# First input projection: slabs 8 to 19 in split fp32r, slabs 0 to 7 in plain float32

## The edit

The first 8 slabs (`PLAIN`) stay in float32. For slabs 8 to 19 the three engines that split weights begin at slab 8, and the operand `ax` is split once into `in_pair`: ScalarE copies its eight chunks to the high part after the squares of `mem`, VectorE subtracts for the low part ahead of its work on slab 3. The products of slabs 8 to 19 become three fp32r products each (`tile3`). The numbering of splits is shifted by the 12 new ones, so each later slab is split by the same engine as before.

```diff
@@ -68,6 +68,7 @@
 AHEAD = 3
 LEADS = ("xa0", "f0", "c", "xa1", "f1", "mix")
 LEAD = 3
+PLAIN = 8
 SLOPES_DIL = [2.0 ** (-8.0 * (h + 1) / 24) for h in range(24)]
 SLOPES_SWA = [2.0 ** (-8.0 * (h + 1) / 16) for h in range(16)]
 
@@ -187,7 +188,7 @@
     return NORMS[name] + (name != "out")
 
 
-PAIRS = {n: i for i, n in enumerate(["q0", "f0", "pw1", "q1", "f1", "win", "moe"])}
+PAIRS = {n: i for i, n in enumerate(["abin", "q0", "f0", "pw1", "q1", "f1", "win", "moe"])}
 ACCS = {n: i for i, n in enumerate(["about", "wo0", "f0", "pw2", "wo1", "f1", "brd", "brs", "wout", "moe"])}
 
 
@@ -246,18 +247,22 @@
 
 def unsplit(s):
 
+    if s < S0["gk"]:
+        return s < PLAIN
     if S0["gk"] <= s < S0["v0"]:
         return (s - S0["gk"]) % 3 == 0
-    return s < S0["gk"] or S0["about"] <= s < S0["q0"] or S0["cw"] <= s < S0["cw"] + CW
+    return S0["about"] <= s < S0["q0"] or S0["cw"] <= s < S0["cw"] + CW
 
 
 def split_no(s):
 
+    if s < S0["gk"]:
+        return s - PLAIN
     if s < S0["v0"]:
-        return s - S0["gk"] - (s - S0["gk"] + 2) // 3
+        return s - PLAIN - (s - S0["gk"] + 2) // 3
     if s < S0["about"]:
-        return s - S0["gk"] - 4
-    return s - S0["gk"] - 4 - 12 - (0 if s < S0["cw"] else CW)
+        return s - PLAIN - 4
+    return s - PLAIN - 4 - 12 - (0 if s < S0["cw"] else CW)
 
 
 def ffn0(name):
@@ -343,6 +348,7 @@
         a_pair = sb("a_pair", "ah", 0, [P, 2, KC, T], F32R)
         ah, al = a_pair[:, 0, :, :], a_pair[:, 1, :, :]
         ax = sb("x_gained", "ah", 0, [P, KC, T])
+        in_pair = sb("in_pair", "yh", 0, [P, 2, KC, T], F32R)
         m_pair = sb("m_pair", "mh", 0, [P, 2, KC, T], F32R)
         mh, ml = m_pair[:, 0, :, :], m_pair[:, 1, :, :]
         yh = sb("yh", "yh", 0, [P, 12, T], F32R)
@@ -778,7 +784,7 @@
                     wait_slab(act, At(max(n for n in range(S0["cw"]) if n % SPLIT == s.base % SPLIT)))
                 elif S0["q0"] <= s.base < S0["q0"] + SPLIT:
                     wait_slab(act, s + -(SPLIT + 12))
-                elif s.base >= S0["gk"] + SPLIT:
+                elif s.base >= PLAIN + SPLIT:
                     wait_slab(act, s + -SPLIT)
                 A.done(act.activation(wh[:, s.base % SPLIT, :], raw[:, slot_of(s.base), :], ACT.Copy), w_hi)
 
@@ -811,6 +817,10 @@
             A.done(act.activation(lam_a, cols[:, C0["a_lambda"]:C0["a_lambda"] + 8], ACT.Abs))
             A.fence()
             A.done(act.activation(lam_e, lam_a, ACT.Exp, scale=-1.0), S("decay_exp"))
+            for c in range(KC):
+                if c % 2:
+                    act.wait_ge(S("x_gained_vector"), c // 2 + 1)
+                A.done(act.activation(in_pair[:, 0, c, :], ax[:, c, :], ACT.Copy), pair_hi)
 
             def mem_hi(l, c):
 
@@ -824,7 +834,7 @@
                 A.done(act.activation(z[:, h, :], z[:, h, :], ACT.Gelu_apprx_tanh), S("gate_gelu"))
 
             for n in range(20):
-                if n + AHEAD >= 20:
+                if n + AHEAD >= PLAIN:
                     split(At(S0["abin"] + n + AHEAD))
                 if n == 5:
                     act.wait_ge(stat_full, 2)
@@ -1490,10 +1500,15 @@
                 V.done(dve.tensor_copy(dst, pw[u % 4][:, 0:T]), empty_v)
 
             for n in range(20):
-                if n + AHEAD >= 20:
+                if n + AHEAD >= PLAIN:
                     split(At(S0["abin"] + n + AHEAD))
                 if n == 1:
                     norm_spread("ab", rstd_b[:])
+                if n == 3:
+                    for c in range(KC):
+                        dve.wait_ge(pair_hi, KC * PAIRS["abin"] + c + 1)
+                        V.done(dve.tensor_tensor(in_pair[:, 1, c, :], ax[:, c, :], in_pair[:, 0, c, :].bitcast(F32),
+                                                 ALU.subtract), pair_lo)
                 if n == 6:
                     norm_diag("mem")
                 for k in ([0, 1] if n == 1 else [n] if n else []):
@@ -2537,10 +2552,19 @@
                 s, u = At(n), USE0["abin"] + n
                 if n >= 4:
                     wait_emptied(pe, u - 4)
-                wait_raw(pe, s)
+                if n < PLAIN:
+                    wait_raw(pe, s)
+                else:
+                    wait_split(pe, s)
                 for k in range(KC):
                     if n == 0:
                         pe.wait_ge(S("x_gained_vector" if k % 2 else "x_gained_scalar"), k // 2 + 1)
+                    if n == PLAIN:
+                        pe.wait_ge(pair_lo, KC * PAIRS["abin"] + k + 1)
+                    if n >= PLAIN:
+                        last = tile3(pw[u % 4][:, 0:T], s, k, in_pair[:, 0, k, :], in_pair[:, 1, k, :], k == 0,
+                                     k == KC - 1)
+                        continue
                     last = pe.matmul(pw[u % 4][:, 0:T], raw[:, slot_of(n), k * P:k * P + P], ax[:, k, :],
                                      start=(k == 0), stop=(k == KC - 1))
                     if (n, k) == (1, 3):
```

## The computation

```python
def mixer_ab(x, norm, w_in, conv_w, conv_b, w_gx, b_gx, w_ga, b_ga, lam, w_pool, b_pool, pool_scale, w_out):
    z = rms_norm(x, norm) @ w_in
    z_gate = z[..., :W_A]
    z_rec = z[..., W_A:2 * W_A]
    z_pool = z[..., 2 * W_A:]
    xr = causal_dwconv(z_rec, conv_w, conv_b)
    y_a = jax.nn.gelu(z_gate) * rg_lru(xr, w_gx, b_gx, w_ga, b_ga, lam)
    y_b = multi_scale_pool(z_pool, w_pool, b_pool, pool_scale)
    return jnp.concatenate([y_a, y_b], axis=-1) @ w_out

def cross_attn(x, mem, norm, mem_norm, wq, wk, wv, wo):
    ...
    m = rms_norm(mem, mem_norm)
    k = (m @ wk).reshape(Bn, M, XA_HEADS, XA_HD)
    ...
```

## Where the time went without the edit

| what | value |
|---|---|
| time, median of three runs | 1631.59 us |
| the profiled execution's time, its span | 1631.2 us |
| TensorE busy | 1479.6 us (91%) |
| VectorE busy | 818.7 us (50%) |
| ScalarE busy | 580.3 us (36%) |
| GpSimd busy | 464.1 us (28%) |
| L783, ScalarE, one high part of a slab, mean | 1054 ns |
| L1345, VectorE, one low part of a slab, mean | 1288 ns |
| L1228, GpSimd, one low part of a slab, mean | 2461 ns |
| L2544, first and last float32 product of `abin` start | 8.9 and 87.3 us |
| mean granted TensorE clock, 30 to 40 us / 40 to 170 us | 0.83 / 1.00 |

### Profiler output for the unedited kernel

One profiled execution on the slowest core, in us unless ns is written; L12 is line 12 of the kernel. 1 busy time (PEld: TensorE's weight loads), 2 busy tenths in 40 slices (PEclk: granted clock), 3 DMA queues, 4 the chain that ended last, 5 costly groups with the idle time before them and its releaser, 6 DMA issues.

```text
span 1631.2 us, 26744 instructions
## 1 busy us (share of the span) xinstructions
PE 1479.6 (91%) x10440; PEld 1177.9 (72%) x10440; DVE 818.7 (50%) x1595; ACT 580.3 (36%) x975; POOL 464.1 (28%) x257
## 2 busy tenths in 40 slices
PE   7999999999999999999999999999998666666687
PEld 6898988999999698989999888888963212222254
DVE  2675357777678774577676863758720000000001
ACT  2362355444453364444445333566420000000001
POOL 0322334555543243365554444222200000000000
PEclk9999999999999999999999999999998878788799
DMA  8464635555558453455562575344699999999997
GB/s 305 142 217 164 208 111 157 185 187 186 183 179 241 169 169 104 152 187 191 180 193 78 189 266 189 104 164 173 270 408 423 428 424 423 426 423 425 425 423 314
DMA packets 77668, 398.96 MB, mean 245 GB/s; under 512 B 8320, under 2 KB 11648, under 8 KB 65792
## 3 DMA queue, kind: packets, MB, share of 16 engines
q1 hardware_dynamic: 76416, 393.33, 65.5%
q10 hardware_dynamic: 1152, 4.23, 0.7%
HBM read 392.99 MB, written 1.05 MB: 242 GB/s over the span
## 4 chain that ended last, share of the span: by engine, by line
PE 65%; issue 28%; DVE 5%; ACT 1%; POOL 1%; DMA 0%; DVEq 0%; SPq 0%; POOLq 0%; ACTq 0%
PE pw L2225 13%; PE pw L2227 7%; PE acc L2218 5%; PE acc L2219 5%; PE acc L2220 5%; PE pw L2544 4%; PE pw L2218 3%; PE pw L2220 3%; PE pw L2219 3%; PE acc L2232 3%; PE acc L2404 1%; PE pw L2314 1%; PE pw L2363 1%; PE pw L2365 1%; PE pw L2364 1%
## 5 line engine op out<-in xcount | busy, mean ns | idle before, releaser
L1228 POOL TENSOR_TENSOR wl<-raw,wh 128x1024 fp32r<-128x1024 f32 x157 | 386.3, 2461 | 579.5 <-ACT wh L783 576.4
L783 ACT ACTIVATE wh<-raw 128x1024 fp32r<-128x1024 f32 x314 | 329.5, 1054 | 265.8 <-PE pw L2227 92.0
L2225 PE MATMUL pw<-a_pair,wh 128*128 128x512 f32 x952 | 339.0, 399 | 4.7 <-POOL wl L1228 2.6
L2227 PE MATMUL pw<-a_pair,wl 128*128 128x256 f32 x952 | 267.3, 281 | 0.0
L1345 DVE TENSOR_TENSOR wl<-raw,wh 128x1024 fp32r<-128x1024 f32 x157 | 202.1, 1288 | 89.1 <-ACT wh L783 88.9
L2225 PEld LDWEIGHTS pw<-a_pair,wh 128*128 128x128 f32 x952 | 179.0, 188 | 47.6 <-DVE cf L1681 5.7
L2218 PE MATMUL acc<-yh,wh 128*128 128x256 f32 x672 | 192.1, 286 | 0.5 <-DVE wl L1345 0.5
L2219 PE MATMUL acc<-yh,wl 128*128 128x256 f32 x672 | 190.1, 283 | 0.0
L2220 PE MATMUL acc<-yl,wh 128*128 128x256 f32 x672 | 190.0, 283 | 0.0
L2227 PEld LDWEIGHTS pw<-a_pair,wl 128*128 128x128 f32 x952 | 179.9, 189 | 0.0
L1239 POOL TENSOR_TENSOR small<-small 128x2 f32<-128x2 f32 x12 | 12.1, 1007 | 506.4 <-DVE small L2202 440.5
(11 more groups left out here) (375 smaller groups left out, 2664.0 us busy)
## 6 DMA issues: line engine op xcount, KB each, us to landing
raw<-in_stream SPq DMA_DIRECT2D x356, 512.0 KB, 3.5
raw<-in_experts SPq DMA_DIRECT2D x27, 2048.0 KB, 40.5
ring_w<-in_experts SPq DMA_DIRECT2D x18, 2048.0 KB, 33.3
ring_y<-in_experts SPq DMA_DIRECT2D x28, 1024.0 KB, 36.3
ring_a<-in_experts SPq DMA_DIRECT2D x10, 2048.0 KB, 35.7
early_e<-in_experts SPq DMA_DIRECT2D x9, 2048.0 KB, 35.1
ring_k<-in_experts SPq DMA_DIRECT2D x9, 2048.0 KB, 36.3
ring_b<-in_experts SPq DMA_DIRECT2D x10, 1024.0 KB, 34.7
```

The lines of the kernel that those rows point to most:

```text
L783: A.done(act.activation(wh[:, s.base % SPLIT, :], raw[:, slot_of(s.base), :], ACT.Copy), w_hi)
L1228: G.done(pool.tensor_tensor(wl[:, s.base % SPLIT, :], raw[:, slot_of(s.base), :], wh[:, s.base % SPLIT, :].bitcast(F32), ALU.subtract), w_ ...
L2225: pe.matmul(bank[:, 0:2 * T], wh[:, s.base % SPLIT, w], pair, start=start, stop=False, skip_group_check=True)
L2227: return pe.matmul(bank[:, 0:T], wl[:, s.base % SPLIT, w], pair[:, 0, :], start=False, stop=stop, skip_group_check=True)
```

## Expected

TensorE was taken to set the pace where the change acts, and TensorE, then expert transfers, to bound the rest. A saving of 6.9 us less 1.3 us of waits gave -5.6 us; forecast 1626.0 us, range 1623.0 to 1631.0.

## Timing with the edit

The edit hardly moved the run time (+0.16%).

The changed kernel takes 1633.92 us (median of 14 runs, 1631.52 to 1637.18) against 1630.53 us (14 runs, 1629.35 to 1632.89) for the kernel before on the same chips: ratio 1.0016, 95% interval 1.0009 to 1.0023, or 2.6 us slower (1.5 to 3.7). The profiled executions have spans of 1632.0 us and 1631.2 us.

A forecast was written before the change was run, and what follows sets the result against it.

The forecast's parts named there:

- The gain on TensorE: First projection, slabs 8 to 19: split products take 2.88 us a slab instead of 3.45, saving 6.9 us over twelve slabs.
- a shift of this early stage reaches the end: Behind the stage, TensorE and finally expert transfers starting as it frees buffers bound the kernel, so -5.6 us carries through.
- The split of the operand: Before the projection, ScalarE's copies and VectorE's eight subtractions (2.8 us) fit idle time between 21.4 and 31.5 us.
- the absorption of VectorE's load: First projection: VectorE may lag three slabs (8.6 us) before TensorE stands, so most is absorbed and 1.3 us lost.
- both terms: VectorE's added load in the first projection: 7 us of splits and up to 12 us of stalls by GpSimd.
- The way to a slower kernel: First projection: stalled VectorE makes TensorE stand, its clock drops; 6.9 us given back, 4 more lost, 1636 us; slower 0.05.

## Review

### Why the prediction was wrong

**The gain on TensorE was sized rightly.** I forecast 12 slabs at 0.57 us, 6.9 us. With the low parts of VectorE and GpSimd both cut to one column each the stage (up to the moment at which VectorE takes slab 19 out of its bank) ended at 80.90 us against 87.67 before, 6.8 us sooner, and the kernel took 0.9964 of the time before. That a shift of this early stage reaches the end of the kernel was right as well.

**The split of the operand was free, as forecast.** I had expected it to fit into idle time from 21 to 32 us. ScalarE did its part from 21.31 us in 2.54 us, VectorE its part from 26.29 us in 2.77 us, and the operation behind them that waits for TensorE (31.51 us before, 32.11 after) still waited 1.49 us. The 0.6 us between the two traces were there before VectorE's part began: the norm's copy started at 20.81 us before and 21.41 after.

**The step that failed is the absorption of VectorE's load.** I had both terms, about 7 us of low parts and up to 12 us of stalls by GpSimd, and then wrote that VectorE may lag three slabs (8.6 us) before TensorE stands, so that most of it is absorbed and 1.3 us are lost. Measured, the last slab was taken out at 89.33 us, where the run with both engines' low parts cut shows that TensorE alone allows 80.90: 8.4 us were lost, so the stage ended 1.7 us later than before instead of 5.6 us sooner. The lead of three slabs only postponed the moment at which TensorE stands, to 63 us, where it first waited for a VectorE low part (0.7 us; 1.8 us at the next but one slab). It is no capacity: the next phase needs VectorE's taps and its emptied banks, and from 86 to 90 us TensorE waited 2.5 us for two of these banks, so the lag was handed on. The first residual behind the stage began 1.3 us later than before. A smaller wait came earlier and was in no term: the two diagonals for the norm of `mem`, stalled from 0.48 to 2.56 us at 39 us, held TensorE for 0.6 us.

**The sum that should have been made** is VectorE's load against its idle time. Before, from 40 to 92 us, it sat idle 17.6 us for TensorE's slabs; the faster products take 6.8 us of that away, which leaves 10.8 (with the low parts of both engines cut to one column each it waited 9.3 us for them). Added were five low parts of 1.21 us (the sixth lies ahead, at 35 us) and 13.9 us of stalls (an estimate from the groups' busy times: low parts of `mem` 3.8 to 10.3 us, taps 13.6 to 16.3, diagonals 0.5 to 2.6, six low parts of weights 9.9 instead of 7.3), 20 us in all. The excess is about 9 us, and 8.4 were measured. Even the 12 us of stalls that I forecast make 18 against 11, which uses up the whole gain.

**The main cause** of the slowdown is that GpSimd's low parts stall VectorE, which then sets the pace of the stage. With GpSimd's six low parts cut to one column each and VectorE's left whole, the kernel took 0.9965 of the time before (0.9952 to 0.9979), the whole gain; the changed kernel took 1.0016 (1.0009 to 1.0023). With VectorE's own six cut and GpSimd's left whole it took 0.9992 (0.9983 to 1.0001), and with all twelve whole on VectorE and none on GpSimd 0.9987 (0.9978 to 0.9996): six more low parts of 1.2 us cost VectorE less than the stalls had. So VectorE's own six low parts count only on top of the stalls; but with all twelve it is full again and gives back 4.2 us of the 6.8 (last slab out at 85.09 us). TensorE itself never waited for a GpSimd low part in the stage: all its waits in the changed kernel were for VectorE, 5.8 us from 38 to 100 us.

The Trainium skill, SBUF — State Buffer, section "Who interferes with whom", states that a VectorE instruction with two SBUF inputs contends with a GpSimd instruction that reads SBUF, that the one that comes second blocks fully, and that one with at most one SBUF input outside the two-port modes does not contend. The traces agree: low parts of `mem` (two SBUF tensors) rose from 510 to 1331 ns, the take-out from PSUM stayed at 422 and 415 ns, and a one-column subtraction took 1118 ns on average with GpSimd's low parts and 234 ns without them.

**The way to a slower kernel** that I named, VectorE stalled in every GpSimd part, TensorE standing at each even slab and a dip of its clock, is what happened in the main, with a granted clock of 0.83 from 70 to 80 us. TensorE stood at two of the even slabs (14 and 16), not at each, and at the end for banks. I priced this way at 1636 us and gave slower 0.05; the kernel took 1633.9. It deserved a larger chance, since the windows of before showed VectorE already 7.88 of 10 us busy at 50 to 60 us.

**What stays open:** the one traced execution of the changed kernel ends its stage 1.7 us later and its span is 0.8 us longer, while the timed runs differ by 2.6 us (1.5 to 3.7), and those of the changed kernel spread more widely (1631.5 to 1637.2 against 1629.4 to 1632.9). Whether the stalls fall differently from one execution to the next was not looked at.

### What to carry to other kernels

When a change speeds up the engine that sets the pace by giving work to others, add up each helper's load, stalls included, against its idle time after the speed-up; run-ahead buffers smooth that sum but do not enlarge it. Here a slow elementwise operation on GpSimd cost VectorE, whose operations mostly had two inputs in SBUF, nearly its whole length (13.9 us of added stalls against six low parts of 2.46 us, 14.8), so halving a job between the two can cost VectorE more than doing all of it: a low part took 2.46 us on GpSimd against 1.2 us on VectorE. A helper that reads 9.65 of 10 us busy may be standing still; count its operations per window.

### What the runs showed of the hardware that was not expected

The stall went by GpSimd's operation and not by the length of VectorE's: with VectorE's low parts cut to one column, two of the 128x1 subtractions took 2.35 us beside GpSimd low parts of 2.6 us (1118 ns on average over five), and 234 ns on average where GpSimd's were cut too. It also hit an operation with one SBUF tensor and a column of scalars: the two 128x128 diagonals together took 2.56 us at 39.15 us, beside a GpSimd low part from 39.08 to 41.43, and 0.48 us in the kernel before. The Trainium skill, SBUF — State Buffer, section "Who interferes with whom", counts such a multiplication by scalars among those that can enter a two-port mode and contend, and the trace agrees. GpSimd is held up as well, though less often: its low part at 52.91 us took 3.08 us, against a mean of 2.46, behind a VectorE low part that ran from 52.51 to 53.73 us, and one sum of 128x255, begun at 62.57 us just behind a VectorE low part of 62.49 us, took 1.60 us where the other three of that shape took 0.61 to 0.86.
